# Retention of an own block half a pair later in a decoder block's mixer, and weight conversions one per three sweep units

**Trace summary.** How to read it: one execution, slowest core, us unless ns; L and a number is a source line. 1 busy time by engine, 2 the same in 40 slices (tenths; PEclk the granted TensorE clock), 3 DMA queues, 4 the chain that set the end, 5 groups by cost and what they waited for, 6 DMA issues and landing times.

```text
span 2092.9 us, 30152 instructions; the slowest of 8 cores (2063.3 to 2092.9 us)
## 1 busy us (share of the span) xinstructions
PE 1377.6 (66%) x8044; PEld 607.9 (29%) x8044; DVE 1280.8 (61%) x2435; ACT 1062.9 (51%) x1881; POOL 400.4 (19%) x388
## 2 busy tenths in 40 slices
PE   0266888776643228367777763787878367896798
PEld 0023333333322113222323331233333123343243
DVE  5356667665643336677879975879898678422222
ACT  0123333333254226767667576685856778324332
POOL 1000000000021222223333221332333223100000
PEclk9878989998866558579999985999999579997799
DMA  9326546774299995336668953567797447663244
GB/s 160 79 45 109 102 98 112 128 120 93 56 168 137 190 109 121 83 81 136 137 139 167 205 123 63 116 142 144 155 213 161 86 85 150 159 199 115 79 146 146
DMA packets 430996, 264.55 MB, mean 126 GB/s; under 512 B 363440, under 2 KB 397232, under 8 KB 429104
## 3 DMA queue, kind: packets, MB, share of 16 engines
q1 hardware_dynamic: 406912, 202.86, 45.5%
q0 software_dynamic: 19312, 43.00, 14.3%
q10 hardware_dynamic: 4608, 16.78, 2.7%
HBM read 209.08 MB, written 35.65 MB: 117 GB/s over the span
## 4 chain that ended last, share of the span: by engine, by line
DVE 26%; PE 26%; DMA 18%; ACT 14%; issue 12%; SPq 2%; DVEq 1%; ACTq 0%; POOL 0%; POOLq 0%
PE ps L365 26%; DMA s_BIGB<-s_BIGB 13%; ACT s_BIGB L585 11%; DVE s_BIGB L787 10%; DVE s_BIGB L970 6%; DMA s_BIGB<-xr 2%; DVE s_BIGA L787 2%; DVE s_BIGB L796 2%; DVE s_BIGA L791 2%; ACT L585 2%; DVE s_st L802 2%; SPq L1147 1%; SPq L1178 1%; DMA s_BIGB<-pos 1%; ACT s_st L585 1%
## 5 line engine op out<-in xcount | busy, mean ns | idle before, releaser
L585 ACT ACTIVATE s_BIGB<-ps 128x512 f32<-128x512 f32 (+4 forms) x1105 | 681.3, 689 | 495.0 <-PE ps L365 289.9
L365 PE MATMUL ps<-s_BIGA 128*128 128x512 bf16 (+1 forms) x2688 | 648.5, 395 | 41.0 <-DVE s_BIGA L791 25.4
L970 DVE TENSOR_TENSOR_SCAN s_BIGB<-s_BIGB 128x257 bf16<-128x257 f32 (+1 forms) x576 | 411.6, 757 | 300.7 <-ACT s_BIGB L585 283.4
L1107 POOL TENSOR_TENSOR s_BIGB<-s_BIGB 128x512 bf16<-128x512 bf16 (+1 forms) x288 | 344.6, 1197 | 858.9 <-ACT s_BIGB L585 858.9
L365 PE MATMUL ps<-s_BIGA,s_BIGB 128*128 128x512 bf16 x1472 | 373.1, 414 | 145.8 <-DVE s_BIGA L791 112.2
L787 DVE TENSOR_TENSOR s_BIGB<-s_BIGB 128x512 bf16<-128x512 bf16 (+3 forms) x678 | 373.9, 591 | 5.6
L365 PEld LDWEIGHTS ps<-s_BIGA 128*128 128x128 bf16 x2688 | 257.6, 102 | 345.6 <-issue 88.4
L365 PE MATMUL ps<-s_BIGB,s_VV 128*64 128x128 bf16 x2176 | 129.5, 244 | 216.0 <-DMA s_BIGB<-s_BIGB 164.8
L365 PEld LDWEIGHTS ps<-s_BIGA,s_BIGB 128*128 128x128 bf16 x1472 | 150.1, 105 | 341.9 <-issue 206.0
L365 PE MATMUL ps<-s_KT,s_sqT 64*128 64x512 bf16 (+1 forms) x576 | 122.4, 416 | 144.5 <-ACT s_BIGB L585 135.5
L787 DVE TENSOR_TENSOR s_BIGB<-ps,s_BIGB 128x256 f32<-128x256 f32 (+2 forms) x176 | 89.3, 541 | 194.0 <-PE ps L365 188.1
(11 more groups left out here) (72 smaller groups left out, 763.5 us busy)
## 6 DMA issues: line engine op xcount, KB each, us to landing
s_BIGA<-wbf SPq DMA_DIRECT2D x184, 512.0 KB, 3.9
wbf<-wsrc POOLq DMA_DIRECT2D x52, 512.0 KB, 10.2
s_BIGB<-xr ACTq DMA_DIRECT2D x32, 512.0 KB, 4.7
s_BIGB<-xt POOLq DMA_DIRECT2D x16, 512.0 KB, 8.6
s_BIGA<-xt SPq DMA_DIRECT2D x32, 256.0 KB, 5.1
out<-s_BIGA SPq DMA_DIRECT2D x32, 256.0 KB, 3.8
s_BIGA<-win POOLq DMA_DIRECT2D x7, 1024.0 KB, 42.3
s_BIGB<-s_BIGB SPq DMA_TRANSPOSE x320, 3.2
```

What stands on the lines that cost most here:

```text
L365: return pe.matmul(out, lhsT, rhs, start=start, stop=stop, skip_group_check=True)
L585: t_.up(act.activation(out=out, in_=in_, func=func, **kw), *name)
L970: t_.up(dve.tensor_tensor_scan(out=RUN[u % 2][:, hh, 0:n + 1], data0=o[:, 0, hh, 0:n + 1], data1=o[:, 1, hh, 0:n + 1], initial=first, op0= ...
L1107: t_.up(pool.tensor_tensor(out=w, in0=w, in1=o, op=ALU.mult), 'g', u)
```

**Starting point.**

| what | before |
|---|---|
| time, median of 3 runs | 2096.96 us (2089.11 to 2131.34) |
| profiled execution, own time | 2095.54 us |
| its span, slowest core | 2092.9 us (cores 2063.3 to 2092.9) |
| TensorE matmul busy | 1377.6 us (66%) |
| VectorE busy | 1280.8 us (61%) |
| ScalarE busy | 1062.9 us (51%) |
| GpSimd busy | 400.4 us (19%) |
| mean granted TensorE clock, slowest core | 0.843 |

**Reference program.**

```python
h = rms_norm(x, g_mix)
rq, rk, rv, rg, sq, sk, sv = jnp.split(h @ w_in, [R, 2*R, 3*R, 4*R, 4*R+S, 4*R+2*S], axis=-1)   # R = S = 512
rq = rotary(split_heads(rq, 4), positions)
rk = rotary(split_heads(rk, 4), positions) * 128 ** -0.5
ro = merge_heads(rms_norm(chunkwise_retention(rq, rk, split_heads(rv, 4)), ret_gn_g)) * silu(rg)
sq, sk = rms_norm(split_heads(sq, 8), sb_q_g), rms_norm(split_heads(sk, 8), sb_k_g)
so = merge_heads(stick_breaking_attention(sq, sk, split_heads(sv, 8)))
x = x + concat([ro, so]) @ w_out
x = x + cross_attention(rms_norm(x, g_xattn), rms_norm(mem, g_mem))   # 4 heads, 256 memory tokens
x = x + jnp.square(relu(rms_norm(x, g_mlp) @ w_up)) @ w_down          # hidden 4096

# chunkwise_retention, per 128-token chunk:
scores = einsum('bhqd,bhkd->bhqk', qi, ki) * decay_in
out = einsum('bhqk,bhkv->bhqv', scores, vi) + einsum('bhqd,bhdv->bhqv', qi * q_decay, state)
state = state * chunk_decay + einsum('bhkd,bhkv->bhdv', ki * k_decay, vi)

# stick_breaking_attention, per 128-query block:
z = einsum('bhqd,bhkd->bhqk', qi, k) * scale
log_one_minus = where(mask, log_sigmoid(-z), 0)
tail = cumsum(log_one_minus, axis=3, reverse=True) - log_one_minus
out = einsum('bhqk,bhkd->bhqd', where(mask, exp(log_sigmoid(z) + tail), 0), v)
```

**Modification.** In the shared order the gate product and the query norm (`rgm`, `sqn`) of own block c stay in block c+1, but `sc`, `u` and `un` move to block c+2, the next own block; `post` moves with them. VectorE waits for `u` of block b-3 before it overwrites the value buffer `ve`. GpSimd issues two conversions per pair from block 14 on instead of from block 18 on (24 in the mixer instead of 22), and in the sweeps one conversion with every third unit instead of one with every unit (28 until unit 81 instead of 30 until unit 29).

```diff
--- before.py
+++ after.py
@@ -53,28 +53,30 @@
 
     order = [('trig', 0), ('trigs', 0), ('trig', 1), ('trigs', 1)] + [('st', b) for b in range(4)] + [('stn', 0)]
     for b in range(NB):
-        c = b - 1
-        back = b > 0 and own(c)
+        c = b - 1 - b % 2
         order += [('rk', b), ('rv', b)]
         if b + 4 < NB:
             order.append(('st', b + 4))
-        if back:
-            order += [('rgm', c), ('sqn', c), ('sc', c)]
+        if own(b):
+            if c > 0:
+                order.append(('sc', c))
+        elif c > 0:
+            order += [('rgm', c), ('sqn', c)]
         order += [('sk', b), ('sv', b)]
-        if back:
+        if own(b) and c > 0:
             order.append(('u', c))
         order.append(('skn', b))
         if b:
-            order.append(('kv', c))
-        if back:
-            order.append(('un', c))
+            order.append(('kv', b - 1))
         if own(b):
+            if c > 0:
+                order.append(('un', c))
             order += [('rq', b), ('rg', b), ('sq', b), ('rgn', b)]
-        if own(b) and b >= 3:
-            order.append(('post', b - 2))
+            if c > 2:
+                order.append(('post', c - 2))
         if b % 4 == 3 and b + 1 < NB:
             order.append(('stn', (b + 1) // 4))
-    order += [('rgm', 31), ('sqn', 31), ('sc', 31), ('u', 31), ('un', 31), ('post', 31)]
+    order += [('rgm', 31), ('sqn', 31), ('sc', 31), ('u', 31), ('un', 31), ('post', 29), ('post', 31)]
     return order
 
 
@@ -888,6 +890,8 @@
                 dve.wait_ge(act_done, at['stn', b // 4])
                 if b >= 3:
                     dve.wait_ge(pe_done, at['kv', b - 3])
+                    if own(b - 3):
+                        dve.wait_ge(pe_done, at['u', b - 3])
                 kd = tok[:, 4 * (b % 2):4 * (b % 2) + 4].unsqueeze(2).to_broadcast([128, 4, 128])
                 stt(ve[b % 3].rearrange("p (h d) -> p h d", h=4), bank(bank_of['rv', b]).rearrange("p (h d) -> p h d", h=4),
                     col(RSQ + b), kd, ALU.mult, ALU.mult, 've', b)
@@ -1084,7 +1088,7 @@
                 if b // 2 + 2 < 16:
                     pool.wait_ge(pe_done, at['sq', b - 1])
                     load_tokens(b // 2 + 2)
-                for _ in range(1 if b < 18 else 2):
+                for _ in range(1 if b < 14 else 2):
                     round_chunk(CAST_ORDER[cast])
                     cast += 1
             elif kind == 'kv' and not own(b):
@@ -1105,7 +1109,7 @@
             w = WQK[u % 4][:, 0:nb * 256].rearrange("p (h b two c) -> p h b two c", h=2, two=2, c=64)[:, :, :, 1, :]
             o = OMB[u % 2][:, 0, :, 1:1 + nb * 64].rearrange("p h (b c) -> p h b c", c=64)
             t_.up(pool.tensor_tensor(out=w, in0=w, in1=o, op=ALU.mult), 'g', u)
-            if cast < N_CHUNKS:
+            if u % 3 == 0 and cast < N_CHUNKS:
                 round_chunk(CAST_ORDER[cast])
                 cast += 1
```

**Effect.** The edit saved 3.0% of the run time.

The changed kernel takes 2043.17 us (median; 2030.12 to 2072.55) where the kernel before took 2114.15 us in the same comparison (2089.11 to 2134.36): faster, ratio 0.970, 95% interval 0.962 to 0.978. The medians and ranges are of all runs; the ratios and their intervals leave out the slow ones, those in which the four cores of one die fell over 1% behind the others at a lower clock or which took over 1.5% more than the shortest. The forecast was 110 us; some 63 us came, by the ratio (0.030 of 2114 us). The profiled execution took 2030.12 us; its slowest core spans 2028.6 us.

The account below looks back on a forecast made before the run. The prediction took TensorE's waits for transposes to limit the projections with retention, and conversions issued with each unit to slow the sweeps' start. Gains of 65 us and 45 us, together 110 us, gave 1987 us; range 1925 to 2050 us.

Parts of the forecast that it names:

- The sweeps, forecast as 45 us less: Start of the sweeps: issuing conversions one in three units instead of with each saves 45 us net.
- 53 us off the first 28 units: Start of the sweeps: the first 28 units at about 4.7 us each instead of 6.6 us, a gain of 53 us.
- 8 us back in the later ones: Sweeps: the 28 conversions left run to unit 81, a loss of some 8 us spread over those units.
- The waits of the retention scores for the DMA transposes would go, 55 us: Projections with retention: 32 to 40 more matmuls before sc remove nearly all TensorE waits for transposes, 55 of 60.0 us.
- The mixer would give 65 us: Projections with retention: 55 us of waits and some 15 us of slow matmuls go, less 5 us: sum 65 us.
- less 5 us for the DMA engines: Projections with retention: two more conversions and a denser schedule load the DMA engines more, 5 us taken off.
- its way to a slower time: Whole kernel, 2150 us: sweeps gain nothing, later units lose 20 us, VectorE late for five banks, 2 us a pair; no chance given.
- Slow matmuls behind a wait, forecast as 15 us: Projections with retention: projection matmuls run slower after a wait for transposes; some 15 us of this should go too.
- Two more conversions in the mixer, forecast as a part of 5 us: Projections with retention: two more conversions, together with a denser schedule, load the DMA engines more and cost 5 us.

**Why the direction was right and the size wrong.**

The main cause of the gain is the rate of the weight conversions in the sweeps: one with every third unit instead of one with every unit. At the median core the first 30 units fell from 191.4 to 123.8 us, and TensorE's waits for transposes in them from 89.4 to 25.4 us. With the conversions alone changed, the kernel took 0.969 of the time before (0.960 to 0.977), the whole change 0.970 (0.962 to 0.978). These ratios are uncertain by 0.8% each, and the changed kernel run again gave some 0.958. By the profiled executions the conversions alone gave 43 us and the whole change 65 us, so their share is two thirds or more. In the first 120 us of the sweeps, on one core, a transpose took 15.6 us to land with a conversion at each unit, and 4.9 us with one at every third. The later retention with the old conversions gave 0.9865 (0.974 to 0.999), and its part in the mixer was 20 us.

1. *The sweeps, forecast as 45 us less.* The forecast was 53 us off the first 28 units and 8 us back in the later ones. Measured at the median core: 67.6 us off the first 30, 12.2 us back in units 30 to 90, 3.5 us off the rest. The mechanism holds and the sum is 59 us. The unit time was sized too high, 4.7 us forecast, 124 us / 30 = 4.1 us measured, because it was taken from the next stretch, at 4.4 us a unit, with a surcharge. The first 30 units are cheaper than that stretch; why was not tested, other pieces of fill between the units would explain it. The Trainium skill's page "DMA: Bandwidth & Descriptors", section "Issuing engines are not separate DMA queues", says that DMAs from the scalar, sync and gpsimd engines run on the same 16 DMA engines and interleave. This case's trace agrees: conversions issued by GpSimd took the landing of transposes issued by SyncE from 4.9 to 15.6 us.

2. *The waits of the retention scores for the DMA transposes would go, 55 us.* They did: TensorE's waits for transposes from 150 to 490 us fell from 56.3 to 4.7 us at the median core. That the rotated queries' transposes now land later, in 12.6 us instead of 6.8 us, cost next to nothing: the scores stand far enough behind.

3. *The mixer would give 65 us: 55 us of waits for transposes and 15 us of slow matmuls behind them, less 5 us for the DMA engines. This is the step that failed:* it gave 14.5 us (419.3 to 404.8 us at the median core). The forecast put no new wait into this sum, with the reason that VectorE's work is only shifted to odd blocks, where TensorE has seven groups of eight matmuls to do. It is shifted so, but what counts is the last operation of that work that frees a bank, for all projections go through five PSUM banks in turn. State update, norm and gate of the older block, the rotation of the new queries, post, and the rotation and scaling of the next block now run on VectorE in one piece, and the gate product, which frees one of the banks, stands at their end. In one pair it ended at 408.87 us, and TensorE, idle for 3.58 us, went on at 409.01 us. Such waits of mostly 3 to 4 us stand in nearly every pair of blocks: 44.8 us from 150 to 490 us, where it had been 4.3 us. 51.6 us of waits for transposes went and 40.5 us of waits for the bank came, 11 us net, and the stage gave 14.5 us. The forecast had this mechanism, at 2 us a pair, only in its way to a slower time; it belonged in the sum, at 3 us a pair. The later retention itself was worth 20 us in the mixer: 419.3 to 399.5 us with the old conversions, and 425.8 to 404.8 us with the new ones. The Trainium skill's page "Perfetto Trace Analysis", section "Matmuls", advises to rotate independent matmul groups through different banks so that the emptying of one overlaps the next group's matmuls. The trace agrees: TensorE runs through 48 matmuls without a gap while the banks in front are emptied, and stops at the one whose bank is emptied 3 us late.

4. *Is it that bank?* With the gate product moved ahead of the next block's projections, nothing else changed, that wait fell to 6.5 us, but the mixer took 396.2 us, beside 409.5 us in the changed kernel and 401.3 us in its repetition (median of cores 0 to 3 in all three). 26.6 us of waits for transposes and 19.5 us for the next bank, the one of the stick-breaking queries, stood there instead. With the mixer's conversions moved away from the load of x as well, the mixer was 384.1 us, and mixer and tail together 409.1 instead of 422.4 us. With the conversions alone moved, the bank wait stayed at 42.9 to 46.1 us and the mixer at 394.7 to 402.3 us on the four cores that kept their clock, and mixer and tail together took no less (423.7 us). So the bank limits the changed kernel, and right behind it stand two other limits of nearly the same height. The forecast took the waits for transposes off and counted on nothing behind them: 65 us off 419.3 us would be 354 us, and no run came below 384.1 us.

5. *Slow matmuls behind a wait, forecast as 15 us: nothing of it shows.* From 150 to 490 us a projection matmul kept TensorE busy for 0.239 us before and 0.240 us after at the median core, and for 0.238 us with the later retention alone. The granted clock of core 2 from 120 to 560 us did go from 0.88 to 0.90. Slow matmuls are still there in the changed kernel: in one pair 16 of them took 5.30 us behind a wait of 2.19 us for a transpose, where 16 others took 3.62 us. What sets their number was not tested.

6. *Two more conversions in the mixer, forecast as a part of 5 us.* They cost 6.5 us with the old retention (419.3 to 425.8 us at the median core) and 5.3 us with the later one (399.5 to 404.8 us). The cores of one execution differ by up to 31 us, so the size fits, and no more can be said.

Left open: what holds the landing of the query transposes at 10.3 us once the conversions and the gate product are both moved. Moving the gate product gave a ratio of 0.951 (0.940 to 0.962), which against the 0.970 of the changed kernel is more than a mixer 5 to 13 us shorter explains. But the changed kernel run again gave some 0.958, and its shortest executions are only 6 to 8 us above those with the gate product moved. Most of that distance is thus the difference between two comparisons of the same kernel.

**What to carry to other kernels.**

A wait that is taken away is worth only its distance to the next limit: before the gain is summed, lay out the order of the busiest helper engine between two of its operations that free a bank, and compare that time with the matmuls that the banks in between can hold. Work moved to where an engine "has room" comes as one piece in an in-order queue, and everything behind it, also what frees a buffer, is late by its length. Large background DMAs belong where no small ones are awaited. To find such places, read the time from issue to landing of the small ones and who waits for them: in the sweeps, where TensorE waited 89.4 us for transposes, spreading the conversions gave 67.6 us, and in the mixer of the changed kernel, where 3 to 5 us of such waits were left, moving them gave nothing.

**What was not expected of the hardware.**

The time to landing of a transpose follows what is in flight beside it, and the rate of bytes does not show it. At the start of the sweeps transposes landed in 4.8 us at a DMA share of 0.84, and in 15.6 us at 1.04 (medians, same core, 580 to 700 us), though the bytes moved a second were nearly equal (145 and 147 GB/s):

```profile
580.00:700.00 120.00, 30.13 (x27) 0.63 0.84 145
```

```profile
580.00:700.00 120.00, 18.77 (x18) 0.63 1.04 147
```

The first row is of the changed kernel, the second of the kernel before; in parentheses are GpSimd's products, one for each unit.
